# Scattering expert result rows in pick order from GpSimd, and reading them back with plain loads

## The chip, the cores and the metric

The kernel runs on one core of one Trainium2 chip. The metric is the device time of one launch in microseconds (us); the times shown are medians of three runs. The engines are named as the profile names them: PE (TensorE), with PEld for its weight loads, DVE (VectorE), ACT (ScalarE), POOL (GpSimd) and SP (SyncE, which here only issues DMAs). A q behind a name is that engine's sequencer.

## The reference, cut to what matters

Two identical layers run over 512 tokens of 1024 channels. A layer has four token mixers and a mixture of experts. All is float32. In the mixture of experts each token picks 8 of 64 experts, and their weighted results are summed:

```python
scores = sigmoid(x @ router_w)                       # 512 x 64
_, top_idx = top_k(scores + router_bias, 8)
top_w = scores[top_idx] / sum(scores[top_idx]) * 2.5
# for every token t and pick k, with e = top_idx[t, k]:
h = silu(x[t] @ w_gate[e]) * (x[t] @ w_up[e])        # 256 wide
routed[t] += (h @ w_down[e]) * top_w[t, k]
out = layer_norm(alpha * x + routed + shared_expert(x) + gated_embedding)
```

The mixers need two 128 x 128 constant matrices: `half_swap` exchanges the halves of the rotary keys, and `centre` subtracts a mean by a matmul.

## The kernel before

A layer has three phases, and each ends with a barrier of all engines: `build_mixers`, `build_experts`, `build_finish`. One short phase, `build_constants`, runs once ahead of both layers; it loads `x`, `ident`, `centre`, `half_swap` and two more tables (L2532).

**Mixers.** PE runs a list of steps in order (`mixer_plan`). It begins with ("xt", k), ("lr",), ("qd", 0), ("qd", 1), ("kvd",), ("rq",), ("kr",), ("rk",), ("krs",), ("q", 0). The step ("krs",) at L1181 is the first that multiplies by `half_swap`. SP issues the weight blocks of these steps into a ring of five slots, then the two rotary tables (L485, L486), and then further blocks as slots come free.

**Experts.** First a routing part (`routing_plan`): router scores, choice of 8 experts per token ("rt"), the shared expert ("sg", "sh", "sd") and the lists of tokens for each expert. DVE makes these lists: it transposes the 0/1 choices, multiplies them by a falling token rank ("lt"), takes the largest 8 values twelve times ("pk"), and PE turns the lists into columns ("lo"). Four "cnt" steps count in which place of its expert's list each token stands, and "places" turns that into a row number for every pick (`pick_row`) and a round (`pick_round`). Then come 48 passes of 128 rows: every expert has 96 slots, so four experts take three passes. For a pass POOL gathers the token rows with an indirect DMA (L1953), PE transposes them and multiplies them by gate, up and down weights, ACT and DVE copy the result into `expert_rows_out` (`y`, two buffers), and SP stores all 128 rows to `y_scratch` with one plain DMA, empty slots too. SP also loads the expert weights. When the last store has landed (L1939), the phase ends. If an expert had more than 96 tokens, further rounds would follow (`build_more_rounds`); the profiled run branches past them.

**Finish.** PE makes a gated embedding in 16 half tiles (its first matmul with `ple_w`, ("pp", 0, 0), follows two small transposes that ACT copies, L2397), DVE adds the eight picked rows of each token tile (L2439; the last tile is summed by PE, L2496), and a layer norm follows. POOL fetches the 32 sets of 128 rows by indirect DMAs with `pick_row` (L2382), 18 of them ahead. SP loads `p`, `ple_w` and the norm's rows, and stores the output.

Of the kernel before, what the change touches and what calls it, by code (L numbers as in the profile page):

```python
# [20 lines left out]
I32 = mybir.dt.int32  # L21
# [34 lines left out]
def shape_constants():  # L56
# [29 lines left out]
        "before": (p[:, None] < p[None, :]).astype(f),  # L86
        "expert_code": np.broadcast_to(np.arange(1, n_exp + 1), (P, n_exp)).astype(f),
        "token_id": (np.arange(4)[None, :] * P + p[:, None]).astype(np.int32),
        "token_rank": np.broadcast_to((seq - tok).astype(f), (n_exp, seq)),
        "no_token": np.full((P, ROUNDS * SLOTS * n_exp // P), seq, np.int32),  # L90
# [199 lines left out]
def build_mixers(nc, ctx, T, layer, W, keep, sem):  # L290
# [11 lines left out]
    centre, half_swap = keep["centre"], keep["half_swap"]  # L302
# [99 lines left out]
    slot_loaded = [sem(f"weights_in_slot{n}") for n in range(WSLOTS)]  # L402
    params_in, alibi_in, s5_in, ln_in = (
# [41 lines left out]
    def _(eng):  # L445
# [40 lines left out]
        eng.dma_start(rope[:, 1, :], T["rope_sin"]).then_inc(rope_in, 16)  # L486
        for step in plan:
# [645 lines left out]
    def _(eng):  # L1133
# [21 lines left out]
        for step in plan:  # L1155
# [20 lines left out]
            elif kind == "krs":  # L1176
# [3 lines left out]
                eng.wait_ge(act_bank_copied, A.nth(("kr",)))  # L1180
                chain(b[:, :], [(half_swap[:, :], kr)]).then_inc(dve_bank_full, 1)  # L1181
# [340 lines left out]
def routing_plan():  # L1522

    steps = [("xt", k) for k in range(8)] + [("rt", i) for i in range(4)] + [("scale",)]
    pk = [("pk", r) for r in range(PICKS)]
    steps += [("sg", 0), ("lt",)] + pk[0:3] + [("sh", 0)] + pk[3:5] + [("sg", 1)] + pk[5:6] + [("sd", 0, 0), ("sd", 0, 1), ("sh", 1)]
    steps += pk[6:8] + [("cnt", 0), ("sg", 2)] + pk[8:9] + [("sd", 1, 0), ("sd", 1, 1), ("sh", 2)] + pk[9:12]
    steps += [("sg", 3), ("lo",), ("cnt", 1), ("cnt", 2), ("sd", 2, 0), ("sd", 2, 1), ("cnt", 3), ("tot",), ("sh", 3), ("sd", 3, 0)]
    return steps + [("first_x",), ("sd", 3, 1), ("places",)]

def build_token_table(nc, ctx, T, keep, sem):

    token_id = ctx.enter_context(nc.sbuf_tensor("token_id", [P, 4], I32))
    cleared, ids_in, listed = sem("token_table_cleared"), sem("token_ids_in"), sem("tokens_listed")
    block = ctx.enter_context(nc.Block())

    @block.gpsimd
    def _(eng):
        eng.dma_start(T["token_table"].rearrange("(p n) o -> p (n o)", p=P), T["no_token"]).then_inc(cleared, 16)
        eng.dma_start(token_id[:, :], T["token_id"]).then_inc(ids_in, 16)  # L1540
        eng.wait_ge(cleared, 16)
        eng.wait_ge(ids_in, 16)
        for i in range(4):
            for k in range(TOP_K):
                eng.indirect_dma_start(T["token_table"], bass.IndirectOffsetOnAxis(keep["slot_id"][:, i, k:k + 1], 0),
                                       token_id[:, i:i + 1], None).then_inc(listed, 16)
        eng.wait_ge(listed, 16 * 4 * TOP_K)


def build_more_rounds(nc, T, layer, W, keep):  # L1550
# [4 lines left out]
    with nc.If(most > SLOTS):  # L1555
        phase(nc, build_token_table, T, keep)
        with nc.Fori(1, ROUNDS) as r:
            with nc.If(most > r * SLOTS):
                phase(nc, build_late_round, T, layer, W, keep, r)
                phase(nc, build_combination, T, keep)  # L1560
# [17 lines left out]
def build_late_round(nc, ctx, T, layer, W, keep, r, sem):  # L1578
# [13 lines left out]
    tokens, token_col = sb("tokens", [SLOTS, n_exp], I32), sb("token_col", [SLOTS, 2], I32)  # L1592
# [8 lines left out]
    tokens_in = sem("tokens_in")  # L1601
# [21 lines left out]
    def _(sp):  # L1623
# [8 lines left out]
        table = T["token_table"].rearrange("(r s e) o -> r s (e o)", s=SLOTS, e=n_exp)  # L1632
        sp.dma_start(tokens[:, :], table[r]).then_inc(tokens_in, 16)
        for n in range(2):
# [977 lines left out]
```

## Time and profile before

| what | value |
|---|---|
| median of three runs | 3088.24 us (3081.64 to 3093.36) |
| profiled execution, its own time | 3083.72 us |
| its span, first to last instruction | 3082.2 us |
| PE busy | 2941.1 us, 95% of the span |
| DVE, ACT, POOL busy | 29%, 18%, 13% |
| DMA traffic | 662.14 MB |
| one expert pass | 12.1 us, 96 of them |

The profile is of one execution. Times within it count from its first instruction; layer 0 is the first half, layer 1 begins at about 1545 us. The views used are the page, the order of instructions in time (start, duration, engine, line, operation, and in brackets how long the engine had been idle and what ended that), the stages table (busy time of each engine in a window, the clock granted to PE as a share of full speed, and the busy share of the DMA engines), and the view of one line with the time from the issue of its DMAs to their landing.

### The profile page before, as it was taken

The numbers are of one execution on the slowest core, as the hardware profiler recorded it, in microseconds if no ns is written. First come the engines' busy times: TensorE is split into PE (matmuls) and PEld (weight loads), VectorE is DVE, ScalarE is ACT, GpSimd is POOL, SyncE is SP. The second block draws the span as 40 slices with busy tenths as digits, with TensorE's granted clock in tenths as the row PEclk, the third lists the DMA queues.
The fourth block names the chain that finished last, engine by engine and source line by source line (L and its number), as shares of the span: only waits on it lengthen the run. The fifth ranks groups of instructions, "written<-read, shape, count | busy, mean of one in ns | idle before, by whom it ended". The sixth has DMA issues, their size and how long they took to land. (4 is left out here: it accounts for less than half of the span.)

```text
span 3082.2 us, 38285 instructions
## 1 busy us (share of the span) xinstructions
PE 2941.1 (95%) x15256; PEld 1356.1 (44%) x15256; DVE 887.8 (29%) x1606; ACT 568.7 (18%) x1200; POOL 415.0 (13%) x572
## 2 busy tenths in 40 slices
PE   8999999899799999998989999998998999999988
PEld 3546544447433333333345465454474333333333
DVE  1112375213521111111711123762135211111117
ACT  2231232110111111111121312321101111111111
POOL 1000067000010000002210000670000100000022
PEclk9999999999999999999999999999999999999999
DMA  7121152330779999997461211523307799999974
GB/s 157 55 68 56 41 106 62 55 115 22 310 299 417 417 418 416 418 419 274 183 129 55 68 55 49 98 62 55 122 15 316 305 418 417 417 417 418 418 273 176
DMA packets 225350, 662.14 MB, mean 215 GB/s; under 512 B 46432, under 2 KB 126976, under 8 KB 175744
## 3 DMA queue, kind: packets, MB, share of 16 engines
q1 hardware_dynamic: 199104, 583.84, 50.5%
q0 software_dynamic: 26048, 75.63, 7.7%
q8 instruction: 128, 2.10, 0.3%
q14 instruction: 70, 0.57, 0.1%
HBM read 614.37 MB, written 61.80 MB: 219 GB/s over the span
## 5 line engine op out<-in xcount | busy, mean ns | idle before, releaser
L1139 PE MATMUL act_bank<-xT,wring 128*128 128x512 f32 (+1 forms) x1728 | 768.1, 598 | 3.9 <-DMA wring<-in_w_in_dram 1.8
L2182 PE MATMUL expert_gu_bank<-expert_w_gu,expert_rows_T 128*32 128x512 f32 (+1 forms) x5120 | 679.5, 594 | 0.0
L1139 PEld LDWEIGHTS act_bank<-xT,wring 128*128 128x128 f32 (+1 forms) x1728 | 321.3, 189 | 409.9 <-issue 407.1
L2182 PEld LDWEIGHTS expert_gu_bank<-expert_w_gu,expert_rows_T 128*32 128x32 f32 (+1 forms) x5120 | 197.6, 115 | 408.5 <-issue 397.1
L2213 PE MATMUL expert_y_bank<-expert_w_dn,expert_hidden 128*32 128x512 f32 (+1 forms) x2560 | 349.9, 596 | 0.9 <-ACT expert_hidden L1996 0.9
L1953 POOL DMA_INDIRECT expert_xg<-x_scratch,expert_token_col x96 | 97.4, 1015 | 1109.9 <-PE expert_x_bank L2156 979.2
L2017 DVE TENSOR_TENSOR expert_hidden<-expert_hidden,expert_gu_bank 128x256 f32<-128x256 f32 x96 | 40.4, 421 | 676.8 <-ACT expert_hidden L1966 676.8
L2213 PEld LDWEIGHTS expert_y_bank<-expert_w_dn,expert_hidden 128*32 128x32 f32 (+1 forms) x2560 | 93.9, 115 | 183.8 <-issue 171.4
L982 DVE SCALAR_TENSOR_TENSOR thm<-thm,dve_bank 128x512 f32<-128x512 f32 x64 | 44.1, 688 | 395.6 <-PE dve_bank L1139 395.1
L1966 ACT ACTIVATE expert_hidden<-expert_gu_bank 128x256 f32<-128x256 f32 x96 | 36.8, 383 | 643.2 <-PE expert_gu_bank L2182 643.2
L2143 DVE COPY expert_rows_out<-expert_y_bank 128x512 f32<-128x512 f32 x96 | 66.4, 692 | 269.2 <-PE expert_y_bank L2213 269.0
L2459 PE MATMUL finish_act_bank<-expert_w_gu,x1T 128*128 128x512 f32 x256 | 117.1, 612 | 21.7 <-PEq L1568 21.7
L2156 PEld LDWEIGHTS expert_x_bank<-ident,expert_xg 128*128 128x128 f32 x768 | 93.1, 194 | 80.5 <-issue 77.9
L1139 PE MATMUL act_bank<-wring,mixT 128*128 128x256 f32 x512 | 111.0, 379 | 3.2 <-issue 3.2
L2156 PE MATMUL expert_x_bank<-ident,expert_xg 128*128 128x128 f32 x768 | 111.3, 288 | 0.9 <-DMA expert_xg<-x_scratch,expert_token_col 0.9
L777 ACT ACTIVATE thm<-act_bank 128x512 f32<-128x512 f32 x64 | 38.1, 595 | 397.0 <-PE act_bank L1139 396.6
L1139 PEld LDWEIGHTS act_bank<-wring,mixT 128*128 128x128 f32 x512 | 97.1, 190 | 17.9 <-issue 4.8
L521 POOL DMA_DIRECT2D work<-const_alibi_dram x2 | 1.1, 575 | 727.3 <-DVE cgT L973 727.3
L2459 PEld LDWEIGHTS finish_act_bank<-expert_w_gu,x1T 128*128 128x128 f32 x256 | 50.4, 198 | 86.8 <-issue 85.9
L2004 ACT COPY expert_rows_out<-expert_y_bank 128x512 f32<-128x512 f32 x96 | 56.2, 585 | 168.9 <-PE expert_y_bank L2213 163.8
L1139 PE MATMUL act_bank<-work 128*128 128x128 f32 (+7 forms) x288 | 69.6, 363 | 5.6 <-DVE work L882 1.8
L2013 DVE COPY expert_rows_T<-expert_x_bank 128x512 f32<-128x512 f32 x96 | 66.4, 692 | 23.5 <-PE expert_x_bank L2156 23.5
(371 smaller groups left out, 2805.6 us busy)
## 6 DMA issues: line engine op xcount, KB each, us to landing
expert_w_gu<-in_exp_w_gate_dram SPq DMA_DIRECT2D x128, 1024.0 KB, 15.4
expert_w_gu<-in_exp_w_up_dram SPq DMA_DIRECT2D x128, 1024.0 KB, 19.5
expert_w_dn<-in_exp_w_down_dram SPq DMA_DIRECT2D x128, 1024.0 KB, 14.8
wring<-in_w_in_dram SPq DMA_DIRECT2D x50, 1024.0 KB, 5.4
y_scratch<-expert_rows_out SPq DMA_DIRECT2D x96, 512.0 KB, 15.1
wring<-in_w_branch_dram SPq DMA_DIRECT2D x12, 1024.0 KB, 5.0
wring<-in_w_out_dram SPq DMA_DIRECT2D x8, 1024.0 KB, 5.1
expert_w_gu<-in_ple_gate_w_dram SPq DMA_DIRECT2D x4, 2048.0 KB, 21.5
```

The costliest lines, as they stand in the source:

```text
L777: act(eng.activation(thm[:, m % 2, :], b[:, :], ACT.Tanh, scale=0.5).then_inc(act_bank_copied, 1), act_bank_copied)
L982: dve(stt(thm[:, m % 2, :], thm[:, m % 2, :], 1.0, b[:, :], ALU.add, ALU.mult).then_inc(dve_bank_copied, 1), dve_bank_copied)
L1139: ins = mm(out, lhs, rhs, start=n == 0, stop=n == len(pairs) - 1)
L1953: pool.indirect_dma_start(xg[:, p % 2, :], None, T["x1_dram"], bass.IndirectOffsetOnAxis(token_col[:, c:c + 1], 0), bounds_check=511, oob_ ...
L2004: act.copy(y[:, p % 2, 0:512], by[0][:, :]).then_inc(y_copied[0], 1)
L2013: eng.tensor_copy(xgT[:, p % 2, 4:8, :].rearrange("p a b -> p (a b)"), bx[1][:, :]).then_inc(x_copied[1], 1)
L2017: eng.tensor_tensor(h[:, p % 2, :], silu[:, p % 2, :], bg[p % 2][:, 256:512], ALU.mult).then_inc(h_ready, 1)
L2143: eng.tensor_copy(y[:, p % 2, 512:1024], by[1][:, :]).then_inc(y_copied[1], 1)
L2156: return pe.transpose(out, src, ident[:, :])
L2182: ins = mm(bg[b][c:c + n, :].rearrange("p (a n) -> p a n", a=2), xgT[:, b, k, c:c + n], w_gu[:, e % R, :, k, :], start=k == 0, stop=k == 7)
L2213: ins = mm(by[n][c:c + m, :], hT[:, k, c:c + m], w_dn[:, e % D, k, 512 * n:512 * n + 512], start=k == 0, stop=k == 1)
L2459: ins = mm(out, lhs, rhs, start=n == 0, stop=n == len(pairs) - 1)
```

## The change

The expert stage now writes each result row to the place of its pick, row 8 * token + pick of `y_scratch`, with an indirect DMA from POOL that leaves empty rows out. To have these numbers, the lists carry pick numbers instead of token ranks; a running sum along the experts (`tensor_tensor_scan`) numbers a token's picks. "cnt" and "places" go, and so do `pick_row` and `pick_round`. The finish stage reads rows by plain loads from SP, ahead of the output stores. The further rounds are rewritten to match. To make room, `centre` and `half_swap` no longer stay in memory for the whole program: each layer's mixers load them again, and ("krs",) waits for both.

```diff
 # mixers, SP
         eng.dma_start(rope[:, 1, :], T["rope_sin"]).then_inc(rope_in, 16)
+        eng.dma_start(half_swap[:, :], T["half_swap"]).then_inc(mats_in, 16)
+        eng.dma_start(centre[:, :], T["centre"]).then_inc(mats_in, 16)
 # mixers, PE, step krs
                 eng.wait_ge(act_bank_copied, A.nth(("kr",)))
+                eng.wait_ge(mats_in, 32)
                 chain(b[:, :], [(half_swap[:, :], kr)]).then_inc(dve_bank_full, 1)
 # experts, SP
-        load(token_rank, T["token_rank"], rank_in)
-        load(before, T["before"], tables_in)
-        load(expert_code, T["expert_code"], tables_in)
+        load(pick_number[:, :], T["pick_number"], tables_in)
+        load(pick_base[:, :], T["pick_base"], tables_in)
...
-            for n in range(2):
-                sp.wait_ge(y_copied[n], p + 1)
-            load(y_rows[p * P:(p + 1) * P], y[:, p % 2, :], y_stored[p % 2])
-        for n in range(2):
-            sp.wait_ge(y_stored[n], 16 * PASSES // 2)
 # experts, POOL
+        for p in range(4):
+            gather(p)
+        for p in range(PASSES):
+            if p + 4 < PASSES:
+                gather(p + 4)
+            for n in range(2):
+                pool.wait_ge(y_copied[n], p + 1)
+            c = p % 3 * (PASSES // 3) + p // 3
+            pool.indirect_dma_start(T["y_dram"], bass.IndirectOffsetOnAxis(row_pick[:, c:c + 1], 0), y[:, p % 2, :], None,
+                                    bounds_check=4095, oob_is_err=False).then_inc(y_stored[p % 2], 16)
+        for n in range(2):
+            pool.wait_ge(y_stored[n], 16 * PASSES // 2)
 # experts, DVE, step rt (four times)
+                dve(eng.tensor_tensor_scan(code[:, i, :], ones[:, 0:64], sel[:, i, :], 0.0, ALU.mult, ALU.add).then_inc(dve_done, 1), dve_done)
...
+                dve(stt(left[:, i, :], code[:, i, :], pick_base[:, i:i + 1], sel[:, i, :], ALU.add, ALU.mult).then_inc(valued, 1), valued)
+                dve(tt(code[:, i, :], code[:, i, :], sel[:, i, :], ALU.mult).then_inc(dve_done, 1), dve_done)
 # experts, DVE, step lo
-                dve(ts(token_col[:, :], b[:, 0:PASSES], -1.0, 512.0, ALU.mult, ALU.add).then_inc(dve_bank_copied, 1), dve_bank_copied)
+                dve(ts(row_pick[:, :], b[:, 0:PASSES], -1.0, 4096.0, ALU.mult, ALU.add).then_inc(dve_bank_copied, 1), dve_bank_copied)
+                eng.wait_ge(*dve.latest)
+                dve(ts(token_col[:, :], row_pick[:, :], 3, None, ALU.logical_shift_right).then_inc(picks_ready, 1), picks_ready)
 # finish, SP
+        for i in range(4):
+            for k in range(TOP_K):
+                n = i * TOP_K + k
+                if n >= NB:
+                    eng.wait_ge(added, n - NB + 1)
+                load(rows[n % NB], picked[i, k], row_in[n % NB])
 # finish, POOL
-                pool.indirect_dma_start(rows[n % NB], None, y_rows,
-                                        bass.IndirectOffsetOnAxis(keep["pick_row"][:, i, k:k + 1], 0)).then_inc(row_in[n % NB], 16)
```

Three places show how instructions move. A row gives the line, the operation, output<-input, and the shape of the DMA. The first is SP at the start of a layer's mixers, where `wring` is the ring of weight slots and `rope` holds the two rotary tables. Before:

```order
L468 ISA
L468 DMA wring<-in_w_in_dram 128x8x256
L485 DMA rope<-const_rope_cos_dram 128x512
L486 DMA rope<-const_rope_sin_dram 128x512
L468 REGISTER_ALU
```

After:

```order
L466 ISA
L466 DMA wring<-in_w_in_dram 128x8x256
L483 DMA rope<-const_rope_cos_dram 128x512
L484 DMA rope<-const_rope_sin_dram 128x512
L485 DMA half_swap<-const_half_swap_dram 128x128
L486 DMA centre<-const_centre_dram 128x128
L466 REGISTER_ALU
```

The two matrices, which stood in `build_constants`, now stand behind both rotary tables in SP's queue, and once in each layer.

The second is POOL in the expert phase. Before, the 48 gathers stand alone:

```order
L1941 UNCONDITIONAL_BRANCH
L1943 MEMSET expert_xg 128x1024
L1945 MEMSET expert_xg 64x1024
L1953 DMA expert_xg<-x_scratch,expert_token_col 128x1024 x48
L2510 UNCONDITIONAL_BRANCH
```

After, its first rows are:

```order
L1938 UNCONDITIONAL_BRANCH
L1940 MEMSET expert_xg 128x1024
L1942 MEMSET expert_xg 64x1024
L1951 DMA expert_xg<-x_scratch,expert_token_col 128x1024 x5
L1962 DMA y_scratch<-expert_rows_out,expert_row_pick 4096x1024
L1951 DMA expert_xg<-x_scratch,expert_token_col 128x1024
```

A store now follows each gather from the fifth on, and the last five rows of the phase's work on POOL are stores; SP's 48 stores are gone.

The third is SP in the finish phase. Before:

```order
L2362 DMA expert_w_gu<-in_p_dram 128x4x256
L2362 ISA
L2362 DMA expert_w_gu<-in_ple_w_dram 128x2x1024
L2362 ISA
L2362 DMA expert_w_gu<-in_ln_g_dram 128x1024
L2362 DMA expert_w_gu<-in_ln_b_dram 128x1024
L2362 DMA out_dram<-x_now 128x1024 x4
```

After, from the load of the norm's rows on:

```order
L2303 DMA expert_w_gu<-in_ln_g_dram 128x1024
L2303 DMA expert_w_gu<-in_ln_b_dram 128x1024
L2303 DMA expert_w_dn<-y_scratch 128x1024 x10
L2303 DMA expert_w_gu<-y_scratch 128x1024 x8
L2303 DMA expert_w_dn<-y_scratch 128x1024 x10
L2303 DMA expert_w_gu<-y_scratch 128x1024 x4
L2303 DMA out_dram<-x_now 128x1024 x4
```

The 32 row loads stand in SP's queue behind `ple_w` and the norm's rows and ahead of the output; POOL issues nothing in this phase any more.

## Rows read from the trace of the kernel before

**Rows 1.** The page, part 1: busy us, share of the span, instructions.

```profile
PE 2941.1 (95%) x15256; PEld 1356.1 (44%) x15256; DVE 887.8 (29%) x1606; ACT 568.7 (18%) x1200; POOL 415.0 (13%) x572
```

**Rows 2.** Stages table: window, us, busy by engine, granted clock, DMA share, GB/s.

```profile
424.50:432.00 7.50, 7.31 (x16) 3.39 (x17) 0.53 (x1) 3.92 (x18) 2.99 (x3) 0.65 0.00 0
570.80:578.00 7.20, 7.19 (x96) 5.05 (x96) 0.00 (x0) 0.00 (x0) 0.00 (x0) 0.61 0.11 33
1455.90:1467.00 11.10, 11.04 (x22) 4.88 (x23) 1.38 (x2) 0.48 (x1) 8.25 (x9) 0.85 1.02 408
...
2110.40:2118.00 7.60, 7.54 (x97) 5.24 (x98) 0.00 (x0) 0.33 (x2) 0.00 (x0) 0.64 0.09 28
...
1200.00:1236.30 36.30, 36.30 (x274) 12.95 (x270) 5.42 (x9) 5.75 (x13) 2.98 (x3) 1.00 1.01 417
```

**Rows 3.** SP in order of time, start of the mixers, layers 0 and 1.

```profile
54.46 0.49 SPq L486 DMA_DIRECT2D rope<-const_rope_sin_dram  x1
...
1591.98 0.59 SPq L486 DMA_DIRECT2D rope<-const_rope_sin_dram  x1
```

**Rows 4.** Issue to landing: line 486 (both layers), and a 64 KB table.

```profile
DMA to landing us min/median/max: 6.5/6.7/6.9
...
expert_hidden<-const_before_dram SPq DMA_DIRECT2D x2, 64.0 KB, 2.6
```

**Rows 5.** PE in order of time, mixers: start, us, line, operation [idle before].

```profile
55.73 1.10 PE L1139 MATMUL dve_bank<-work,half_swap 128*128 128x512 f32 x2
...
424.47 1.53 PE L1150 MATMUL act_bank<-ident,work 128*128 128x128 f32 x4 [3.88 <-ACT thm L777]
...
570.81 1.12 PE L1467 MATMUL act_bank<-s5keep,odT 128*64 128x128 f32 x8 [8.35 <-DMA rope<-s_kernel_scratch]
...
1593.58 1.10 PE L1139 MATMUL dve_bank<-work,half_swap 128*128 128x512 f32 x2
```

**Rows 6.** DVE, SP and PE in order of time, end of layer 1's expert stage.

```profile
2972.00 0.69 DVE L2143 COPY expert_rows_out<-expert_y_bank 128x512 f32<-128x512 f32 x1 [3.87 <-PE expert_y_bank L2213]
...
2972.78 0.32 SPq L1892 DMA_DIRECT2D y_scratch<-expert_rows_out  x1
...
2982.57 8.95 PE L2459 MATMUL finish_act_bank<-expert_w_gu,x1T 128*128 128x512 f32 x16 [10.64 <-PEq L1568]
```

**Rows 7.** Issue to landing of that store, and of single POOL gathers (850, 2929, 3033 us).

```profile
DMA to landing us min/median/max: 2.6/2.6/2.6
...
DMA to landing us min/median/max: 3.7/3.7/3.7
...
DMA to landing us min/median/max: 7.8/7.8/7.8
...
DMA to landing us min/median/max: 5.9/5.9/5.9
```

**Rows 8.** POOL: its last gather in two phases, and its sequencer's DRAIN behind each.

```profile
2929.34 1.00 POOL L1953 DMA_INDIRECT expert_xg<-x_scratch,expert_token_col  x1 [11.10 <-PE expert_x_bank L2156]
...
3033.11 1.09 POOL L2382 DMA_INDIRECT expert_w_gu<-y_scratch,pick_row  x1 [0.30 <-issue]
...
L2510 POOLq DRAIN  x1: 10052/10052/10052, 2929.1 to 2929.1; - x1
...
L2510 POOLq DRAIN  x1: 8334/8334/8334, 3032.0 to 3032.0; - x1
```

**Rows 9.** PE and ACT in order of time, early finish stage of both layers.

```profile
1455.96 2.62 PE L2459 MATMUL finish_dve_bank<-expert_w_gu 128*128 128x512 f32 x4 [2.15 <-DMA expert_w_gu<-in_ple_w_dram]
...
2992.96 0.58 ACT L2397 COPY expert_w_gu<-finish_act_bank 128x512 f32<-128x512 f32 x1 [0.33 <-PE finish_act_bank L2463]
...
2994.30 1.96 PE L2459 MATMUL finish_dve_bank<-expert_w_gu 128*128 128x512 f32 x4 [1.38 <-DMA expert_w_gu<-in_ple_w_dram]
```

**Rows 10.** PE in order of time, routing part of layer 0.

```profile
810.22 0.41 PE L2156 MATMUL expert_h_bank<-ident,expert_rows_T 128*128 128x128 f32 x2 [3.05 <-DVE expert_rows_T L2119]
...
849.21 1.16 PE L2156 MATMUL expert_x_bank<-ident,expert_xg 128*128 128x128 f32 x8 [0.51 <-DMA expert_xg<-x_scratch,expert_token_col]
```

More of the change, by code:

```diff
@@ L85, in shape_constants @@
         "chunk_keep": np.broadcast_to((tok % CHUNK != 0), (P, seq)).astype(f),
[L86 to L90, printed above, removed]
+        "pick_number": np.broadcast_to(np.arange(1, TOP_K + 1), (P, TOP_K)).astype(f),
+        "pick_base": (TOP_K * (np.arange(4)[None, :] * P + p[:, None]) - 1 - TOP_K * seq).astype(f),
     }
@@ L301, in build_mixers @@
     x, ident, ones, eps = keep["x"], keep["ident"], keep["ones"], keep["eps"]
-    centre, half_swap = keep["centre"], keep["half_swap"]
+    centre, half_swap = sb("centre", [P, P]), sb("half_swap", [P, P])
     rope = sb("rope", [P, 2, 512])
@@ L1526, in routing_plan @@
     steps += [("sg", 0), ("lt",)] + pk[0:3] + [("sh", 0)] + pk[3:5] + [("sg", 1)] + pk[5:6] + [("sd", 0, 0), ("sd", 0, 1), ("sh", 1)]
[L1527 to L1547, printed above, removed]
+    steps += pk[6:8] + [("sg", 2)] + pk[8:9] + [("sd", 1, 0), ("sd", 1, 1), ("sh", 2)] + pk[9:12]
+    steps += [("sg", 3), ("lo",), ("sd", 2, 0), ("sd", 2, 1), ("tot",), ("sh", 3), ("sd", 3, 0)]
+    return steps + [("first_x",), ("sd", 3, 1)]
 def build_more_rounds(nc, T, layer, W, keep):
@@ L1679, in body @@
                 gather(e + 2, j % 2)
+            store(e, i, j)
         expert_loop(pool, body)
@@ L1726, in body @@
                 ins.then_inc(y_full[n], 1)
+        pe.wait_ge(listed, PICKS)
+        pe.matmul(lists_bank[:, :], lists[:, :], ident[0:n_exp, 0:n_exp], start=True, stop=True).then_inc(lists_full, 1)
         flip_x(0, 0, 0)
@@ L1766, in _ @@
         dve.memset(xg[:, :, :], 0.0).then_inc(x_cleared, 1)
+        for r in range(PICKS):
+            best = lists[:, 8 * r:8 * r + 8]
+            if r:
+                dve.wait_ge(left_over, r)
+            dve.max(best, vals[r % 2]).then_inc(listed, 1)
+            dve.wait_ge(listed, r + 1)
+            dve.match_replace(vals[(r + 1) % 2], best, vals[r % 2], 0.0).then_inc(left_over, 1)
+        dve.wait_ge(lists_full, 1)
+        dve.tensor_scalar(picks[:, :], lists_bank[:, :], -1.0, 4096.0, ALU.mult, ALU.add).then_inc(tokens_ready, 1)
+        dve.wait_ge(tokens_ready, 1)
+        dve.tensor_scalar(tokens[:, :], picks[:, :], 3, None, ALU.logical_shift_right).then_inc(tokens_ready, 1)
         dve.nop().then_inc(h_ready, 2)
@@ L1827, in build_experts @@
     keys_act = [s for s in plan if s[0] in ("rt", "sh") or (s[0] == "xt" and s[1] % 2)]
-    keys_dve = [s for s in plan if s[0] in ("cnt", "tot", "sg", "sd", "lt", "lo") or (s[0] == "xt" and not s[1] % 2)]
+    keys_dve = [s for s in plan if s[0] in ("tot", "sg", "sd", "lt", "lo") or (s[0] == "xt" and not s[1] % 2)]
     def sb(name, shape, dt=F32):
@@ L1947, in _, with gather @@
         pool.wait_ge(x1_stored, 16)
-        pool.wait_ge(dve_bank_copied, V.nth(("lo",)))
-        for p in range(PASSES):
+        pool.wait_ge(picks_ready, 1)
+        def gather(p):
             if p >= 2:
@@ L2258, in _ @@
                 ins.then_inc(dve_bank_full, 1)
-            elif kind == "cnt":
-                i = a[0]
-                pe.wait_ge(chosen, i + 1)
-                pe.wait_ge(tables_in, 32)
-                chain(V.bank(step)[:, 0:64], [(ones[:, :], sel[:, j, :]) for j in range(i)] + [(before, sel[:, i, :])]).then_inc(dve_bank_full, 1)
             elif kind == "tot":
+                pe.wait_ge(chosen, 4)
                 chain(V.bank(step)[:, 0:64], [(ones[:, :], sel[:, j, :]) for j in range(4)]).then_inc(dve_bank_full, 1)
@@ L2371, in _ @@
         eng.wait_ge(stored, 64)
-    @block.gpsimd
-    def _(pool):
-        y_rows = T["y_dram"].rearrange("e s d -> (e s) d")
-        for i in range(4):
-            for k in range(TOP_K):
-                n = i * TOP_K + k
-                if n >= NB:
-                    pool.wait_ge(added, n - NB + 1)
-                pool.indirect_dma_start(rows[n % NB], None, y_rows,
-                                        bass.IndirectOffsetOnAxis(keep["pick_row"][:, i, k:k + 1], 0)).then_inc(row_in[n % NB], 16)
     @block.scalar
```

160 lines of the change are left out of this document (50 added, 110 removed).

## Prediction

> **What bounds the kernel now.** I read the page first: PE is busy for 95% of the span and no other engine for a third of it [rows 1]. So an edit costs or gains only where it opens or closes a gap of PE, and I then looked for PE's gaps at the places that the change touches.
>
> In the expert stage there is none. Three passes take 36.3 us, PE is busy for all of them at full clock, and the DMA engines are at a share of 1.01 with 417 GB/s [rows 2]. Both look full, but only PE sets the pace: a late weight block would show as idle time of PE. The stage is 96 such passes, 1162 us, and the part of the change that gives it its name, stores without empty rows, lies here. It takes 2 x (6144 - 4096) rows of 4 KB, 16.8 MB of 662 MB, off a resource for which PE does not wait. I cost it at nothing.
>
> PE does have gaps at the seams between stages: 10.64 us at the end of the experts [rows 6], short ones in the finish stage [rows 9] and in routing [rows 10]. And PE has no gap at the first use of `half_swap`, at 55.73 and 1593.58 us [rows 5], which is where the change adds a wait. The clock matters too. After an idle stretch of 3.88 us PE ran the next 7.5 us at a granted clock of 0.65, and after 8.35 us the next 7.2 us at 0.61 [rows 2, 5]. So a stretch was partly at 1.2 and partly at 2.4 GHz. The work lost is the stretch times what is missing to 1: 7.5 x 0.35 = 2.6 us and 7.2 x 0.39 = 2.8 us, and in layer 1 7.6 x 0.36 = 2.7 us.
>
> **The change part by part.** The sum is for both layers, against the profiled execution's 3083.7 us.
>
> (a) `build_constants` loads two 64 KB tables fewer ahead of the first barrier: 131 KB at 417 GB/s [rows 2] are 0.3 us. Gain 0.3, between 0 and 1.
>
> (b) The reload of `half_swap` and `centre`. SP issues the sine table at 54.46 us for 0.49 us and it lands 6.9 us after the issue, at 61.3; in layer 1 it is 1591.98 + 6.5 = 1598.5 [rows 3, 4]. The two matrices stand right behind it in the same queue. If they land in their turn, the second is there about 0.3 us later (131 KB at 417 GB/s), at 61.6 and 1598.8. PE reaches ("krs",) at 55.73 and 1593.58 [rows 5] and now waits for both. Everything behind it on PE, the whole rest of the mixers, is queued behind this wait. The stalls are 5.9 and 5.2 us, 11.1 in all. DVE waits for the sine table in any case, so it gains nothing and loses little; PE has under 2 us of gaps in the next 60 us into which the delay could sink, and I count on none of it. Bounds: if the tables took as long as the 64 KB table that landed in 2.6 us [rows 4] from issues at about 55.0 and 55.5 us, the stalls would be 2.4 and 2.1 us; at the other end 1 us more for each, 13 us.
>
> (c) The clock behind these stalls. Gaps of 3.88, 8.35 and a like one in layer 1 were each followed by a loss of 2.6 to 2.8 us [rows 2]. A stall of 5 to 6 us lies between them: 2 x 2.7 = 5.4 us, bounds 3.4 to 5.7.
>
> (d) The end of the expert stage. DVE's last copy ends at 2972.69, SP issues the store at 2972.78 and it lands 2.6 us later, at 2975.4 [rows 6, 7]; then follow the barriers, and PE starts at 2982.57. Afterwards POOL issues it. I take 0.5 us from copy to issue. No row shows a scatter; the nearest are gathers, 3.7 us to landing for one with little beside it, 5.9 us in the busy finish stage [rows 7]. I take 3.7, since no other traffic is left here. And a second thing comes in: POOL leaves a phase through a DRAIN. It ends at 2929.1 + 10.05 = 2939.2, 2.0 us after the gather issued at 2929.34 landed (7.8 us later), and in the finish stage at 3040.4, 1.4 us after the landing at 3033.11 + 5.9 [rows 7, 8]. Now these are hidden by the other engines' work. For the last store they would stand on the path: 1.7 us. So 2972.69 + 0.5 + 3.7 + 1.7 = 2978.6 instead of 2975.4, a loss of 3.2 us in each layer, 6.4. Bounds: 0.1 + 3.7 and no tail, 1.1 us a layer; 0.7 + 5.9 + 2.0, 5.9 us a layer.
>
> Within the stage a store on POOL comes behind gather(p + 4), whose wait (PE's transposes of the pass) ends some 3 us before the copies of the pass do. POOL is busy for 2.98 of 36.3 us [rows 2] and would be at twice that. A buffer of `y` is needed again 24.2 us after its copy, and gathers in this stage land in 7.8 us [rows 7]. Nothing is late.
>
> (e) The finish stage. `ple_w` now meets no gathers from POOL, as the row loads queue behind it. PE waits for it 2.15 and 1.38 us [rows 9]. But in layer 1 ACT's copy ends at 2993.54 and PE starts at 2994.30, so only 0.7 us of the 1.38 go, and by the same 0.7 us 1.5 of the 2.15. What is late next is that copy. In layer 0 the 11.1 us from there on ran at 0.85 of the clock [rows 2], 1.7 us lost, while layer 1 ran on at full speed after its shorter wait; with the wait gone I expect this back. Gain 0.7 + 1.5 + 1.7 = 3.9, bounds 0 and 4.5. DVE's first row sum comes over 20 us after the stage's start, and by then the first eight rows (4 MB behind 2.5 MB at 417 GB/s, 16 us) are in.
>
> (f) Routing. Of the three tables ahead of the shared weights and of the store of x, 224 KB, two tiny ones remain: 0.5 us of transfer and one issue, 0.8 us earlier. PE's wait of 3.05 us [rows 10] shrinks by that. The four "cnt" steps (20 small matmuls, about 2.4 us of PE) and "places" go too, but PE then waits for the first gather, now by 0.51 us [rows 10], and that comes only as early as the lists do. The three new DVE operations in each "rt" (about 0.25 us each, 3 us in all) are hidden by the first shared matmuls, 7 us long. The extra operation in "lo", 0.25 us, is on the way to the gather and takes back what the first "cnt" gave. Gain 0.8 a layer, 1.6; if the longer wait for the gather lowers the clock as in (e), a loss of up to 1.8.
>
> Sum: -0.3 + 11.1 + 5.4 + 6.4 - 3.9 - 1.6 = +17.1 us. On the profiled execution this is 3100.8. The median of the three runs lies 4.5 us above that execution, and which of the two a new median will resemble I cannot tell; I add half: **3103**.
>
> **The rivals.**
>
> The tables overtake the queue (ends at no measurable change). Small transfers might land soon after their issue instead of behind the backlog. Then (b) is 4.5 us instead of 11.1, and (c), by the loss behind the 2.15 us gap, 3.4 instead of 5.4: 8.6 us less, 3094. It decides this case if the second matrix lands before about 58.5 us. For it: the 64 KB table at 2.6 us [rows 4]. Against it: that one had an empty queue, and here the sine table, issued in the same queue, took 6.5 to 6.9. The Trainium skill (DMA: Bandwidth & Descriptors, Anatomy of one DMA) gives a DMA about 2.0 us plus its bytes at 436 GB/s, by which each matrix would land some 2.2 us after its issue; the trace has 6.5 us and more for the sine table beside it.
>
> The seams cost more (slower). The scatter with its DRAIN at the upper ends of (d), 5.4 us more, and a lowered clock behind the wait for the first gather in both layers, 3.4 us more: 3112. For it: 5.9 us is what a POOL gather with 128 full rows took. Against it: the last pass has empty rows, and a wait of 3.05 us in routing passed without a lowered clock.
>
> The wait costs nothing (faster or unchanged). If the matrices were there when PE comes, the sum would be +0.6, 3086. It would take a landing within 1 us of the issue; no row has that.
>
> **How the numbers follow.** Forecast 0.66, tables overtake 0.18, seams cost more 0.12, wait costs nothing 0.04. About 0.5% (15.4 us) is what a measurement of this kernel can tell from no change. The forecast's own sum, 17.1, lies only 1.7 us above that; with some 3 us of spread from (b), (d) and (e) I put 0.45 of its 0.66 above. Slower: 0.45 + 0.12 = 0.57; within: 0.21 + 0.18 + 0.02 = 0.41; faster 0.02. The range runs from the second case to the third, 3091 to 3113, and leaves out the last case and the tails.
>
> **What would show it.** PE idle for 5 to 6 us ahead of the `half_swap` matmul of ("krs",), ended by the landing of `centre`, with a granted clock near 0.65 behind it. The expert passes still 12.1 us, DMA share a little lower. PE's gap at the end of the experts 13 to 14 us instead of 10.6. No wait for `ple_w`. If passes grow longer than 12.1 us, the stores matter where I say that they don't; if the gap at ("krs",) is under 3 us, (b) is wrong.

## The result: 1.2% slower

| | before | after |
|---|---|---|
| median of 4 runs each, us | 3087.87 (3081.64 to 3093.36) | 3125.14 (3119.58 to 3126.61) |
| span of the profiled execution, us | 3082.2 | 3118.1 |
| granted TensorE clock, mean | 0.981 | 0.977 |

The ratio is 1.0118, 95% interval 1.0103 to 1.0134. The spans differ by 35.9 us, and that is the sum to explain; the prediction had 17.1. The page of the kernel after, part 1: busy us, share of the span, instructions (beside [rows 1]):

```profile
PE 2945.3 (94%) x15216; PEld 1354.8 (43%) x15216; DVE 887.7 (28%) x1574; ACT 568.5 (18%) x1200; POOL 444.9 (14%) x604
```

PE has 40 matmuls fewer and yet 4 us more of busy time (a lowered clock makes the same work longer), and POOL has 30 us more. PE is idle for 32 us more. The DMA traffic fell from 662.14 to 645.07 MB, about the 16.8 MB that the prediction worked out for the empty rows. Where the time went, the next views show.

**The reload.** PE in order of time at the ("krs",) step in both layers (start, us, operation, [idle before <- releaser]):

```profile
61.62 1.19 PE L1139 MATMUL dve_bank<-work,half_swap 128*128 128x512 f32 x1 [5.99 <-DMA centre<-const_centre_dram]
...
1616.81 1.74 PE L1139 MATMUL dve_bank<-work,half_swap 128*128 128x512 f32 x2 [4.89 <-DMA centre<-const_centre_dram]
```

The line that issues `centre`: issue to landing in both layers.

```profile
DMA to landing us min/median/max: 5.1/5.2/5.4
```

The stretches behind the stalls (window, us, busy by engine, granted clock, DMA share, GB/s):

```profile
61.60:68.60 7.00, 6.98 (x10) 3.00 (x11) 1.98 (x3) 0.00 (x0) 0.00 (x0) 0.58 0.78 245
1616.80:1623.80 7.00, 6.99 (x13) 3.00 (x14) 2.10 (x4) 0.00 (x0) 0.00 (x0) 0.76 0.76 240
```

In [rows 5] these two matmuls had no wait. Behind the stalls 7.0 x 0.42 = 2.9 us and 7.0 x 0.24 = 1.7 us of PE's work are lost.

**The end of the expert stage.** DVE, POOL and PE in order of time, layer 1, and PE in layer 0:

```profile
2998.29 0.69 DVE L2126 COPY expert_rows_out<-expert_y_bank 128x512 f32<-128x512 f32 x1 [3.86 <-PE expert_y_bank L2196]
2999.82 0.97 POOL L1962 DMA_INDIRECT y_scratch<-expert_rows_out,expert_row_pick  x1 [3.58 <-DVE expert_rows_out L2126]
...
3018.23 1.19 PE L2392 MATMUL finish_act_bank<-expert_w_gu,x1T 128*128 128x512 f32 x1 [20.00 <-PEq L1548]
...
1464.20 10.16 PE L2392 MATMUL finish_act_bank<-expert_w_gu,x1T 128*128 128x512 f32 x16 [19.60 <-PEq L1548]
```

POOL's sequencer by line, layer 1: the end of its wait for the stores, and the DRAIN of the stage's exit (ns, start in us).

```profile
L1965 POOLq EVENT_SEMAPHORE  x1: 17/17/17, 3003.0 to 3003.0; - x1
...
L2443 POOLq DRAIN  x1: 7897/7897/7897, 3003.3 to 3003.3; - x1
```

The releaser that is named, PE's own sequencer at the barrier of line 1548, is only the last of a chain. From the end of DVE's copy at 2998.98 it is 0.84 us to the issue, 3.2 us to the landing (POOL is past its wait of line 1965 at 3003.0), and then a DRAIN of 7.90 us, with all that POOL had issued landed, which ends at 3011.2. The barriers, the branch and PE's start take the other 7.0 us; before it was 7.2 us from the landing. This DRAIN alone, once in each layer, is each time a fifth of the whole loss. Before, the same place had a gap of 10.64 us [rows 6], and 11.05 us in layer 0.

**Routing and the passes.** PE in order of time at the start of the passes, both layers:

```profile
859.90 1.16 PE L2139 MATMUL expert_x_bank<-ident,expert_xg 128*128 128x128 f32 x8 [1.62 <-DMA expert_xg<-x_scratch,expert_token_col]
...
863.82 1.07 PE L2165 MATMUL expert_gu_bank<-expert_w_gu,expert_rows_T 128*32 128x512 f32 x8 [1.04 <-DVE x_now L2109]
...
2411.86 1.56 PE L2139 MATMUL expert_x_bank<-ident,expert_xg 128*128 128x128 f32 x8 [2.41 <-DMA expert_xg<-x_scratch,expert_token_col]
2413.22 3.19 PE L2135 MATMUL expert_gu_bank<-expert_rows_out,expert_rows_T 128*128 128x512 f32 x4
2417.45 1.07 PE L2165 MATMUL expert_gu_bank<-expert_w_gu,expert_rows_T 128*32 128x512 f32 x8 [1.04 <-DVE x_now L2109]
```

Three passes in the middle of the stage (beside [rows 2]):

```profile
1211.00:1247.30 36.30, 36.30 (x274) 12.93 (x270) 5.42 (x9) 5.78 (x12) 6.05 (x6) 1.00 1.00 403
```

The wait for the first gather has grown from 0.51 us [rows 10] and, in layer 1, 0.44 us to 1.62 and 2.41 us, and behind it stands a wait of 1.04 us that was not there. In layer 1 the clock fell as well: four matmuls of line 2135 take 3.19 us there and 1.88 us in layer 0. Three passes take 36.3 us as before, with POOL at twice its work and 403 in place of 417 GB/s.

**The finish stage.** PE in order of time, layer 0 (line 2392's next group, where `ple_w` had been waited for in [rows 9]):

```profile
1476.45 1.12 PE L2392 MATMUL finish_dve_bank<-expert_w_gu 128*128 128x512 f32 x2 [0.68 <-ACT expert_w_gu L2332]
```

No wait for `ple_w` is left, only ACT's copy, as forecast. The stretch behind it (in the stages table, as above) runs at the full clock, where it ran at 0.85 before [rows 2]:

```profile
1476.40:1487.50 11.10, 11.05 (x26) 5.05 (x27) 1.65 (x3) 0.60 (x1) 0.00 (x0) 1.00 1.02 397
```

But the stage's first 16 matmuls, shown above, take 10.16 us. The same in the kernel before:

```profile
1443.76 8.65 PE L2459 MATMUL finish_act_bank<-expert_w_gu,x1T 128*128 128x512 f32 x16 [11.05 <-PEq L1568]
```

In layer 1 they take 9.69 in place of 8.95 us [rows 6]. Behind a gap of 20 us more of the work runs at the lower clock than behind one of 11: 1.5 and 0.7 us are lost.

The sum, each place from the shift of PE's work between the traces; (f) ends where PE starts on the first gathered rows, and the passes begin there:

| step | forecast, us | measured, us |
|---|---|---|
| (a) fewer constants, first microseconds | -0.3 | -0.4 |
| (b) stalls at ("krs",) | +11.1 | +10.9 |
| (c) clock behind them | +5.4 | +4.6 |
| (d) end of the expert stage | +6.4 | +8.55 and +9.36 = +17.9 |
| (e) finish stage | -3.9 | -1.8 and +0.2 = -1.6 |
| (f) routing | -1.6 | +0.1 |
| expert passes | 0 | +1.2 and +2.9 = +4.1 |
| elsewhere in the mixers | 0 | +2.0 and -1.7 = +0.3 |
| sum | +17.1 | +35.9 |

### The profile page after: what moved, and what is told of

Same layout as the page of the kernel before. It is cut to its first block and busy times, and to the rows that moved or that the text cites. A ratio compares the mean times of both kernels' runs of the same rounds, so it can differ in the third digit from the quotient of the medians.

```text
span 3118.1 us, 38255 instructions
## 1 busy us (share of the span) xinstructions
PE 2945.3 (94%) x15216; PEld 1354.8 (43%) x15216; DVE 887.7 (28%) x1574; ACT 568.5 (18%) x1200; POOL 444.9 (14%) x604
## 2 busy tenths in 40 slices
DMA packets 225476, 645.07 MB, mean 207 GB/s; under 512 B 50784, under 2 KB 131328, under 8 KB 175872
## 5 line engine op out<-in xcount | busy, mean ns | idle before, releaser
L1962 POOL DMA_INDIRECT y_scratch<-expert_rows_out,expert_row_pick x96 | 96.3, 1004 | 374.6 <-DVE expert_rows_out L2126 367.2
L1139 PEld LDWEIGHTS act_bank<-wring,mixT 128*128 128x128 f32 x512 | 97.1, 190 | 17.9 <-issue 4.8
## 6 DMA issues: line engine op xcount, KB each, us to landing
expert_w_dn<-in_exp_w_down_dram SPq DMA_DIRECT2D x128, 1024.0 KB, 10.9
expert_w_dn<-y_scratch SPq DMA_DIRECT2D x40, 512.0 KB, 10.9
```

The source lines that it names most:

```text
L1139: ins = mm(out, lhs, rhs, start=n == 0, stop=n == len(pairs) - 1)
L1962: pool.indirect_dma_start(T["y_dram"], bass.IndirectOffsetOnAxis(row_pick[:, c:c + 1], 0), y[:, p % 2, :], None, bounds_check=4095, oob_is ...
```

## Experiments

The time of each kernel is set against the kernel before in runs of the same chip and hour; medians of the kernel before were 3087 to 3094 us there. Where a few us matter, the gap itself is read.

**What is the DRAIN?** The theory: it is work that POOL does for every DMA that it issued in the stage. The rival is the prediction's reading, that it ends 1.4 to 2.0 us behind the last landing, and that the scatter is special. First the kernel before with one part of the change, POOL as the issuer, but plain stores:

```diff
 # SP, pass p
-            load(y_rows[p * P:(p + 1) * P], y[:, p % 2, :], y_stored[p % 2])
 # POOL, pass p, behind gather(p + 4) and the waits for y_copied
+            pool.dma_start(y_rows[p * P:(p + 1) * P], y[:, p % 2, :]).then_inc(y_stored[p % 2], 16)
```

> The kernel before with one part of the change alone: the stores of the expert rows are issued by POOL in the order of the changed kernel, but as plain stores of all 128 rows, no scatter. Theory A (the DRAIN is work that POOL does after any DMA of its own, however it landed): PE's gap at the end of the experts is 17 to 20 us instead of 10.6 to 11.1, the DRAIN row there about 8 us, the kernel 13 to 18 us slower than before. Theory B (a DRAIN of that length belongs to the scatter): the DRAIN is under 2.5 us, the gap at most 13 us, the kernel at most 5 us slower. In both the passes stay 12.1 us long, since PE doesn't wait for a store.

Measured: 3116.32 us, ratio 1.0064 (1.0042 to 1.0086), that is 13 to 27 us slower than the kernel before. POOL's DRAIN in layer 1, by line, and PE's gap, in order of time:

```profile
L2519 POOLq DRAIN  x1: 7902/7902/7902, 3008.8 to 3008.8; - x1
```

```profile
3023.64 1.19 PE L2468 MATMUL finish_act_bank<-expert_w_gu,x1T 128*128 128x512 f32 x1 [19.32 <-PEq L1568]
```

Theory A. The DRAIN is as long as with the scatter, to 5 ns, and the gaps are 19.80 and 19.32 us. So scatter, row order and empty rows have no part in this cost: the issuer has. (Its profiled execution also holds a wait of 7.3 us for a weight block in the mixers, of which more below.)

The probe: in the kernel before, POOL waits until everything has landed ahead of each exit.

```diff
+                eng.wait_ge(ln_in, 32)                 # mixers, behind the two ln loads
+            pool.wait_ge(x_in[n], 16 * PASSES // 2)    # experts, n = 0, 1
+            pool.wait_ge(y_copied[n], 45)
+            pool.wait_ge(row_in[n % NB], 32)           # finish, n = 30, 31
```

> The kernel before, where POOL waits at the end of each stage until its own DMAs have landed (25 plain loads in the mixers, 48 gathers in the experts, 32 gathers in the finish stage), in the expert stage besides until the copies of pass 44, 20 us and more after the last landing. All of it lies beside PE's work, so the time should not change. It is read from POOL's DRAIN rows, 5.6, 10.1 and 8.4 us in the kernel before. Theory A (work of its own at each DRAIN): about 5, 8 and 6 to 8 us again, counted from their later start. Theory B (it ends 1.4 to 2.0 us after the last landing, as the prediction read it): all under 2.5 us. Theory C (it ends a set time after the last issue): 0 to 2 us in mixers and finish stage, nothing in the expert stage.

Measured: 3089.69 us in its one run. The three DRAINs of layer 0, behind 25, 48 and 32 DMAs:

```profile
L2517 POOLq DRAIN  x1: 797/797/797, 652.0 to 652.0; - x1
...
L2517 POOLq DRAIN  x1: 3973/3973/3973, 1410.9 to 1410.9; - x1
...
L2517 POOLq DRAIN  x1: 2671/2671/2671, 1505.6 to 1505.6; - x1
```

B and C both fall: in the expert stage the last landing is 8 us past and the DRAIN still takes 3.97 us. A is right in kind and wrong in size. With the 7.90 us behind 96 DMAs the durations lie on a line: (7.90 - 3.97) / 48 = 0.082 and (3.97 - 2.67) / 16 = 0.081 us for each DMA that POOL issued in the stage. The 25 plain parameter loads of the mixers, of 0.5 to 1024 KB, cost 0.032 each; why less stays open. The line is a rate that fits these counts; what POOL does in that time no row shows.

If it is a backlog, it can be worked off early. One instruction more in the changed kernel:

```diff
                                     bounds_check=4095, oob_is_err=False).then_inc(y_stored[p % 2], 16)
+            if p == PASSES - 4:
+                pool.drain()
```

> The changed kernel with one instruction more: POOL drains behind the store of pass 44, beside PE's work, with only the stores of passes 45 to 47 still to come. The probe and the plain-store kernel gave DRAINs with everything landed of 2.67 us behind 32 DMAs of POOL in the stage, 3.97 us behind 48 and 7.90 us behind 96, 0.082 us for each. Theory D (a DRAIN works off each DMA that POOL issued since its last DRAIN): the early one takes some 7.6 us, beside work, the one at the stage's end 0.2 to 0.4 us, PE's gaps of 19.6 and 20.0 us shrink to about 12.2, and the kernel is 15 us faster than the changed one, near 3110. Rival E (the cost hangs on all that was issued in the stage, whatever was drained): the last DRAIN stays at 7.9 us and nothing is gained. Rival F (the early DRAIN holds POOL up so long that a later store comes late): the gap stays above 13 us.

Measured: 3107.52 us, ratio 1.0047 (1.0027 to 1.0067). The early DRAINs of both layers and that at the exit of layer 1, by line, then PE's gap there:

```profile
L1965 POOLq DRAIN  x2: 12279/12530/12780, 1418.5 to 2964.5; - x2
...
L2445 POOLq DRAIN  x1: 299/299/299, 2995.9 to 2995.9; - x1
```

```profile
3003.46 1.19 PE L2394 MATMUL finish_act_bank<-expert_w_gu,x1T 128*128 128x512 f32 x1 [12.65 <-PEq L1548]
```

Theory D: 0.30 us behind the last three stores, gaps of 11.62 and 12.65 us. The early one is 12.3 to 12.8 us long, not 7.6, and costs nothing. Probably it also waits for the store just ahead of it: in the changed kernel such a store takes 8.8 us (median) to land.

One thing was left. In [rows 8] a DRAIN begun ahead of the landing ended only 2.0 us behind it, where the probe has 3.97 for the same 48 DMAs. The next kernel's theory G was made from such pairs. SP, not POOL, waits for the last stores:

```diff
 # SP, end of the stage
+        for n in range(2):
+            sp.wait_ge(y_stored[n], 16 * PASSES // 2)
 # POOL, end of the stage
-        for n in range(2):
-            pool.wait_ge(y_stored[n], 16 * PASSES // 2)
```

> The changed kernel, where SP and no longer POOL waits at the end of the expert stage until the last stores have landed, so that POOL's DRAIN begins right behind its last issue and not behind the landing. In the kernel before, a DRAIN begun ahead of the last landing ended 2.01 us after it (48 DMAs of POOL in the stage), 1.36 us (32) and 0.42 us (25); begun after it, in the probe, it took 3.97, 2.67 and 0.80 us. Theory G (a DRAIN goes over the stage's DMAs twice, 0.041 us for each, and only the second time has to follow the last landing): PE's gaps of 19.6 and 20.0 us become 15.4 to 17.5 us, the kernel is 5 to 8 us faster than the changed one, 3117 to 3120. Rival H (the whole 7.9 us follow the landing of a scatter, whoever waits): gaps of 19 to 20 us, nothing gained. Rival I (the reading of the kernel before, 1.4 to 2.0 us behind the landing whatever the count): gaps of 13.5 to 14 us, 12 us faster.

Measured: 3117.04 us, ratio 1.0076 (1.0055 to 1.0096). The last issue and PE's gap, layer 1, in order of time; then by line the landing and the DRAIN:

```profile
2999.68 0.97 POOL L1964 DMA_INDIRECT y_scratch<-expert_rows_out,expert_row_pick  x1 [3.58 <-DVE expert_rows_out L2126]
...
3015.63 2.04 PE L2392 MATMUL finish_act_bank<-expert_w_gu,x1T 128*128 128x512 f32 x2 [17.55 <-PEq L1548]
```

```profile
DMA to landing us min/median/max: 3.2/3.2/3.2
...
L2443 POOLq DRAIN  x1: 9109/9109/9109, 2999.5 to 2999.5; - x1
```

The issue ends at 3000.65, and the DRAIN some 7.9 us later, at 3008.6: 5.7 us behind the landing at 3002.88. H would have put it at 3010.8, I at 3004.3 to 3004.9. G's times fit: once over the DMAs until 3004.6, then, as the store has landed, the second time until 3008.6. The gaps of 17.48 and 17.55 us lie at the upper end of what G allowed. That POOL really goes over its DMAs twice is a reading of these times; no row shows it.

**The exit without its tail.** In the changed kernel the last two scatters go into the finish stage, where POOL has nothing else to do (a cut; the buffer `y` and `row_pick` outlive the expert stage for it):

```diff
-        for p in range(PASSES):
+        for p in range(PASSES - 2):
             if p + 4 < PASSES:
                 gather(p + 4)
 # build_finish, POOL: the scatters of passes 46 and 47, counted by late_stored
+        store_last_passes(pool, T, keep, late_stored)
 # build_finish, SP, ahead of the row loads
+        eng.wait_ge(late_stored, 32)
```

> The changed kernel, but POOL issues the scatters of the last two passes at the start of the finish stage, whose row loads wait for them; their buffer and row numbers outlive the expert stage. Theory (all that is lost at the end of the expert stage is POOL's last issue, its landing and the DRAIN behind it): PE's gap there falls from 19.6 and 20.0 us to about 8 us, less than the 10.6 to 11.1 of the kernel before, since no store is waited for at all; 24 us less than the changed kernel, about 3101. Rival 1 (the DRAIN takes as long when the last issue lies a pass earlier, and starts only when that store has landed): the DRAIN then ends near the last copy, the gap is 9 to 12 us. Rival 2 (what is saved comes back in the finish stage, whose first rows come late): the finish stage grows by 3 us or more per layer.

Measured: 3098.85 us, ratio 1.0013 (0.9996 to 1.0030), where the changed kernel has 1.0118, and not to be told from the kernel before. PE's gap in layer 1, and POOL's DRAIN:

```profile
2999.42 2.05 PE L2419 MATMUL finish_act_bank<-expert_w_gu,x1T 128*128 128x512 f32 x2 [8.06 <-PEq L1569]
...
L2470 POOLq DRAIN  x1: 7730/7730/7730, 2980.9 to 2980.9; - x1
```

Gaps of 7.80 and 8.06 us: both rivals fall. POOL's DRAIN starts at 2980.9, takes 7.73 us behind 94 DMAs, and ends ahead of the last copy; the finish stage didn't grow. The gaps are 23.7 us shorter than the changed kernel's and the span 20.1 us: layer 1's mixers hold waits of 6.2 us for weight blocks in place of 4.9 us for `centre`, and the rest was not taken apart.

**The tables.** The stall at ("krs",) was forecast right, so the question was only what it is worth and how it is best avoided. `half_swap` resident again, `centre` waited for at its first use:

```diff
-    centre, half_swap = sb("centre", [P, P]), sb("half_swap", [P, P])
+    centre, half_swap = sb("centre", [P, P]), keep["half_swap"]
 # ("krs",)
-                eng.wait_ge(mats_in, 32)
 # ("gc", i), the first use of centre
+                eng.wait_ge(mats_in, 16)
```

> The changed kernel with one part undone: half_swap is kept resident again, centre is still reloaded in each layer, but PE waits for it only at its first use, late in the mixers. Theory (the stall and the clock behind it are lost time): PE's waits of 5.99 and 4.89 us at the ("krs",) step go, and with them the losses of clock behind them, 2.9 and 1.7 us: 15.5 us less than the changed kernel, about 3109 to 3110. Rival (the delay is soaked up by slack of other engines in the mixers): 8 us less or under, 3117 or more, with new waits of PE for DVE within 60 us behind the step.

Measured: 3109.74 us, ratio 1.0054 (1.0034 to 1.0073); the span is 16.5 us shorter than the changed kernel's, against 15.5 expected. Nothing was soaked up. PE's waits of over 0.6 us from 12 to 100 us, that for the barrier at the start left out:

```profile
PE act_bank L1138 <- DVE work L881: 0.9, 1, 0.9
PE act_bank L1138 <- ACT xT L663: 0.7, 1, 0.7
```

Not SBUF but another place in a queue was tried next, SP's front:

```diff
+        eng.dma_start(half_swap[:, :], T["half_swap"]).then_inc(mats_in, 16)
+        eng.dma_start(centre[:, :], T["centre"]).then_inc(mats_in, 16)
         for n in range(WSLOTS):
             load_block(n)
```

> The changed kernel, with the two loads of half_swap and centre moved from behind the weight blocks and the rope tables to the front of SP's queue. Theory (the wait is for the turn in the queue): PE's wait at the ("krs",) step of 5.99 and 4.89 us is gone, the span is 12 to 16 us shorter than that of the changed kernel, less up to 1 us for two issues ahead of the first weight block. Rival (a reloaded table is late wherever it stands, since the DMA engines are full of weights): a wait of 2 us or more stays.

Measured: 3126.19 us in its one run. The stall is gone, so the rival falls, and yet nothing is gained, so the theory's time falls too: PE waits for weight blocks, 2.0 and 5.3 us in layer 0, 3.6 and 4.0 us in layer 1. Waits of 4.4 to 7.3 us for such a block also stand, in one layer each, in the traces of three kernels without this edit, so it might have been chance. Hence the same kernel again:

> The tables-first kernel once more, now with its time measured in rounds: its one look showed no wait for the tables but waits for weight blocks of 2.0 and 5.3 us in layer 0 and 3.6 and 4.0 us in layer 1. Theory (two table issues ahead of the weight blocks delay these every time): the same waits again in both layers, and a time like that of the changed kernel, 3120 to 3128. Rival (such a wait for a weight block comes by chance, as it did in one layer of three of the other runs): at most one layer with it, and a time of 3108 to 3114.

Measured: 3126.95 us, ratio 1.0128 (1.0111 to 1.0144). SP's first issues and PE's wait in order of time, then the landing of the third weight block (issued at 14.14), and last the same block's in the changed kernel (issued at 13.47):

```profile
11.51 0.33 SPq L481 DMA_DIRECT2D half_swap<-const_half_swap_dram  x1
11.89 0.43 SPq L482 DMA_DIRECT2D centre<-const_centre_dram  x1
12.54 0.68 SPq L466 DMA_DIRECT2D wring<-in_w_in_dram  x1
...
47.63 2.93 PE L1139 MATMUL act_bank<-xT,wring 128*128 128x512 f32 x3 [7.39 <-DMA wring<-in_w_in_dram]
```

```profile
DMA to landing us min/median/max: 33.4/33.4/33.4
```

```profile
DMA to landing us min/median/max: 19.2/19.2/19.2
```

Waits for weights in both layers again: with the edit waits this long stand in four layers of four, without it in three of 22. So the edit brings them about, though not it alone. With two tables of 64 KB, 0.3 us of transfer, ahead of it, that block lands 14 us later than in the changed kernel and 9 us later than in the kernel before (24.6 us there). The same block took 33.2 us in the plain-store kernel too, which has no such tables, and 11.5 to 25.2 us in the ten other traces. What sets it stays open. Last, the tables at the front of POOL's queue:

```diff
+        load(half_swap[:, :], T["half_swap"], mats_in)
+        load(centre[:, :], T["centre"], mats_in)
         load(w_lr2[:, :], W["gla_w_lr2"][layer], params_in)
```

> The changed kernel, with half_swap and centre loaded by POOL at the front of its own queue of small parameter loads instead of by SP behind the weight blocks. Theory (it is the place in SP's queue that makes the tables late, and at the front of SP's queue they make the weights late): neither the wait of 6 and 4.9 us at the ("krs",) step nor the waits of 2.0 to 5.3 us for weight blocks that the tables-first kernel showed are there; about 15 us less than the changed kernel, 3108 to 3111, as with half_swap kept resident. Rival (128 KB more in the first microseconds of a stage delay the weight blocks, by whichever queue they come): waits for weight blocks of 5 us and more in both layers, 3118 or more.

Measured: 3107.88 us, ratio 1.0081 (1.0058 to 1.0104), span 3103.0. PE's waits from 12 to 100 us in layer 0:

```profile
PE act_bank L1139 <- DMA wring<-in_w_in_dram: 1.2, 1, 1.2
PE act_bank L1139 <- DVE work L882: 0.9, 1, 0.9
```

The theory holds in the main. In layer 0 the tables are in 4.3 and 5.8 us after their issue, no wait for them is left in either layer, the waits for weights are 1.2 us and, in layer 1, 2.4 us, and the span is within 1.4 us of the kernel with `half_swap` resident, for no SBUF.

**The new wait of 1.04 us.** In the changed kernel with the banks of DVE's routing steps in another order:

```diff
-    A, V = Ring([spare, by[0], bh], keys_act), Ring([bg[0], bg[1], by[1]], keys_dve)
+    A, V = Ring([spare, by[0], bh], keys_act), Ring([bg[1], by[1], bg[0]], keys_dve)
```

> The changed kernel with only the PSUM banks of VectorE's routing steps rotated by one, as they stood before four steps were taken out of the list. Theory (PE's new gap of 1.04 us in each layer, at the first gate and up products, is a wait for the bank that the last sum of the shared expert holds): the gap is gone in both layers, and nothing else moves; 2 us, less than runs can tell, so it is read from the gap. Rival (the wait is for the flip of the first gathered rows, which come late): a gap of about 1 us stays there, ended by the copy of those rows.

PE in order of time, layer 0:

```profile
860.18 1.16 PE L2139 MATMUL expert_x_bank<-ident,expert_xg 128*128 128x128 f32 x8 [1.90 <-DMA expert_xg<-x_scratch,expert_token_col]
861.17 1.88 PE L2135 MATMUL expert_gu_bank<-expert_rows_out,expert_rows_T 128*128 128x512 f32 x4
862.99 1.92 PE L2165 MATMUL expert_gu_bank<-expert_w_gu,expert_rows_T 128*32 128x512 f32 x16
```

The wait is gone in both layers; the wait for the first gather ahead of it is 0.3 and 0.6 us longer. Its one run took 3125.51 us: the span is 5.9 us longer than the changed kernel's, and layer 1's mixers hold waits of 9.1 us for weight blocks in place of 4.9 us for `centre`. So the gain can be read from the gap alone. Taking the four "cnt" steps out of the list moved steps behind them to other banks of the three, and the last sum of the shared expert into the bank that the first expert product needs.

**All three repairs together**, that is `half_swap` resident, the last two scatters later, and the banks:

> The changed kernel with three repairs: half_swap resident, the last two scatters issued in the finish stage, and the PSUM banks of the routing steps rotated so that the first gate and up products don't wait for the last sum of the shared expert. Theory (the three costs stand apart and add up): 16.5 us from the first and 20 to 26 us from the second, as measured alone, and 2 x 1.04 us from the third: 3078 to 3083, 0.2 to 0.4% faster than the kernel before. Rival (they overlap, or the clock takes part of it back): about 3090, no difference from the kernel before.

Measured: 3084.55 us (median of 12), the kernel before 3091.82; ratio 0.9976 (0.9957 to 0.9995), span 3078.7. The gap at the end of the experts, layer 1:

```profile
2978.72 2.05 PE L2418 MATMUL finish_act_bank<-expert_w_gu,x1T 128*128 128x512 f32 x2 [7.86 <-PEq L1568]
```

The costs add up: 3118.1 - 3078.7 = 39.4 us against the 16.5 + 20.1 + 2.1 = 38.7 of the parts, by spans and the gap. Each is one trace, and the waits for weight blocks differ by more than this between traces, so that they meet within 0.7 us is partly luck. This version beats both kernels, the one before by a quarter of a per cent.

## Why the prediction was wrong

The direction was right (slower), the time was not: 3103, range 3091 to 3113, against 3125.

**(a), (b) and (c) hold.** The matrices took their turn in SP's queue; the stalls are 5.99 and 4.89 us against 5.9 and 5.2. The rival that tables overtake the queue falls here, and its ground can be seen: with nothing ahead of them in the queue the two loads landed within 1.9 us of their issue. Behind the backlog they took 5.1 to 5.4. The Trainium skill (DMA: Bandwidth & Descriptors, Anatomy of one DMA) states about 2.0 us plus the bytes at 436 GB/s for DMAs that GpSimd issues, by which an estimate for 64 KB is 2.2 us. The two loads of SP that found the queue empty, 1.8 and 1.9 us, come near it; the same two issued by GpSimd took 4.3 and 5.8 us beside the weight blocks. The clock cost 4.6 us in place of 5.4, since layer 1's dip was smaller (a granted clock of 0.76 for 7.0 us).

**(d) is the step that failed**, 17.9 us in place of 6.4, and 11.5 of the 18.8 us missed. The mechanism was named: last issue on POOL, landing, DRAIN, all on the path. Two of its three terms were close (0.84 for 0.5 us, 3.2 for 3.7). The third, "1.7 us" of DRAIN, was 7.90. It came from reading the end of the DRAIN in [rows 8] against the last landing. Those rows also say how long it lasted, 10.05 and 8.33 us, and the two stages differ in their number of DMAs, 48 and 32, as their tails do, 2.0 and 1.4. Both tails are 0.04 us for each DMA. So the rows allowed a rate, and the prediction took a constant. Two things then multiplied it: the change doubles POOL's DMAs in the stage to 96, and POOL waits for its stores before the DRAIN begins, so that no part of it runs beside a landing. The upper bound, 2.0 us, was made of the same two rows and couldn't reach it.

**(e) is 2.3 us short.** Its own terms held. The wait for `ple_w` went, down to ACT's 0.68 us, and in layer 0 the clock behind it came back: 1.00 in place of 0.85 over 11.1 us. What took 2.2 us of this away is not in (e): (d)'s gap of 20 us cost more of the clock at the stage's start, 1.5 and 0.7 us. (e) was priced with its neighbour left as it was. So (d) cost some 20 us in all.

**(f) gained nothing**, and the passes lost 4.1 us. The shorter load queue did not bring the first gather forward: in layer 0 PE starts on its rows 63.7 us after the stage's first matmul, where it was 63.8 us before. PE, with less to do until then, waited 1.1 and 2.0 us longer for it; what held the lists back was not taken apart. In layer 1 the clock fell behind that wait, about 1.7 us, which the prediction had as a possible loss. The 1.04 us per layer of the bank order was not seen at all: only the edit's own operations were costed, not that removing entries renumbers those behind them.

**The passes, costed "at nothing"**, hold where it was meant, in the steady state: 36.3 us for three.

The +2.0 us elsewhere in layer 0's mixers are probably no part of the change. They contain two waits of 1.1 us for DVE (line 1078), which the probe, a kernel before with waits on POOL alone, has in both layers.

## What to carry to other kernels

Count the DMAs that an engine issues in a stage before its last one is moved there: at the stage's exit POOL pays for all of them, and it pays in full if it first waits for the landing. Hand the last stores to the next stage, or drain a few passes early. When a small load is needed soon, look at its queue: here what stood ahead of it set its landing, but putting it first shifts the wait to what it now delays; look for a queue with nothing urgent in it.

## What the runs showed that I had not expected

- POOL's DRAIN at a stage's exit costs 0.082 us for each gather, scatter or plain 512 KB store that POOL issued since its last DRAIN (3, 32, 48, 94 and 96 of them: 0.30, 2.67, 3.97, 7.73 and 7.90 us), with everything landed. Begun ahead of the last landing, up to half of it runs beside the flight: the tails behind the landing are 2.0, 1.4 and 0.4 us for 48, 32 and 25 DMAs, and the full costs 3.97, 2.67 and 0.80. With 96 it was 5.7 of 7.90 us behind a store that took 3.2 us to land.
- With two loads of 64 KB ahead of the weight blocks PE waits 7 to 8.5 us a layer for weights, in two traces of two and both layers, and in layer 0 one block lands 9 to 14 us later than in the kernels before and after the change. One trace without these loads has such a late block too.
- A gap of 20 us in place of 11 costs PE another 0.7 to 1.5 us of lowered clock in the matmuls behind it.
